# Order of the last value product and the rope scores between latent attention heads

**Trace summary.** How to read it: one execution, slowest core, us unless ns; L and a number is a source line. 1 busy time by engine, 2 the same in 40 slices (tenths; PEclk the granted TensorE clock), 3 DMA queues, 4 the chain that set the end, 5 groups by cost and what they waited for, 6 DMA issues and landing times.

```text
span 2551.3 us, 33490 instructions
## 1 busy us (share of the span) xinstructions
PE 2478.6 (97%) x12202; PEld 2049.3 (80%) x12202; DVE 1514.1 (59%) x1983; ACT 868.7 (34%) x1291; POOL 756.7 (30%) x442
## 2 busy tenths in 40 slices
PE   8999999999999999999999989999999999999998
PEld 6777787787787888888888878788888888788887
DVE  7856674735557877777421573377677764633454
ACT  4232222223224554544100232165666652222121
POOL 3232232332333555555344412201000003222221
PEclk9999999999999999999999989999999999999999
DMA  5134243421423223223644211100000001111112
GB/s 182 42 116 140 99 149 109 136 78 50 165 98 116 99 99 131 99 101 135 234 174 147 82 44 34 58 1 18 8 8 8 9 9 60 34 41 33 40 43 74
DMA packets 54418, 210.71 MB, mean 83 GB/s; under 512 B 6420, under 2 KB 7700, under 8 KB 49082
## 3 DMA queue, kind: packets, MB, share of 16 engines
q1 hardware_dynamic: 50340, 194.92, 22.4%
q10 hardware_dynamic: 3990, 14.59, 1.6%
HBM read 173.30 MB, written 38.55 MB: 83 GB/s over the span
## 4 chain that ended last, share of the span: by engine, by line
PE 85%; DVE 9%; issue 3%; ACT 1%; DMA 1%; POOL 1%; DVEq 0%; ACTq 0%; SPq 0%; POOLq 0%
PE PS L736 38%; PE PS L1047 16%; PE PS L1076 9%; PE PS L1333 5%; PE PS L1265 4%; PE PS L1271 3%; PE PS L1307 2%; PE PS L906 1%; PE PS L941 1%; PE PS L1255 1%; DVE SC L2397 1%; PE PS L787 1%; PE PS L776 1%; PE PS L1487 1%; DVE PT L2883 1%
## 5 line engine op out<-in xcount | busy, mean ns | idle before, releaser
L736 PE MATMUL PS<-H,w_hl 128*128 128x512 f32 x4368 | 1032.1, 395 | 16.8 <-POOL w_hl L673 4.0
L736 PEld LDWEIGHTS PS<-H,w_hl 128*128 128x128 f32 x4368 | 818.4, 189 | 206.4 <-issue 23.7
L685 POOL CAST w_hl<-w_raw 128x1024 fp32r<-128x1024 f32 x138 | 154.7, 1121 | 1540.7 <-PE PS L736 962.5
L687 POOL TENSOR_TENSOR w_hl<-w_raw,w_hl 128x1024 fp32r<-128x1024 f32 x138 | 347.6, 2519 | 11.0
L1047 PE MATMUL PS<-BT,WS 128*128 128x512 f32 x1056 | 246.9, 389 | 0.0
L1076 PE MATMUL PS<-FFD,w_hl 128*128 128x512 f32 x1056 | 239.9, 389 | 0.1
L1047 PEld LDWEIGHTS PS<-BT,WS 128*128 128x128 f32 x1056 | 198.2, 188 | 41.6 <-issue 0.5
L1076 PEld LDWEIGHTS PS<-FFD,w_hl 128*128 128x128 f32 x1056 | 198.1, 188 | 41.7 <-DVEq L2520 0.5
L1047 PE MATMUL PS<-B,WS 128*128 128x512 f32 x792 | 190.9, 395 | 3.6 <-issue 3.6
L1047 PEld LDWEIGHTS PS<-B,WS 128*128 128x128 f32 x792 | 151.2, 191 | 35.7 <-issue 4.0
L692 POOL TENSOR_TENSOR WS<-w_raw,WS 128x512 fp32r<-128x512 f32 x88 | 140.0, 1601 | 73.3 <-ACT WS L1808 73.0
(11 more groups left out here) (350 smaller groups left out, 3101.3 us busy)
## 6 DMA issues: line engine op xcount, KB each, us to landing
w_raw<-in_units SPq DMA_DIRECT2D x186, 512.0 KB, 3.7
AW<-in_ada SPq DMA_DIRECT2D x48, 512.0 KB, 4.3
ff_part<-FFS SPq DMA_DIRECT2D x20, 1024.0 KB, 4.8
FFD<-ff_part SPq DMA_DIRECT2D x20, 1024.0 KB, 5.8
X<-in_x SPq DMA_DIRECT2D x8, 512.0 KB, 9.2
x_part<-SC SPq DMA_DIRECT2D x8, 512.0 KB, 2.6
X<-x_part SPq DMA_DIRECT2D x4, 1024.0 KB, 8.7
out<-X SPq DMA_DIRECT2D x16, 256.0 KB, 2.1
```

Of the source, the lines that this page charges most:

```text
L685: pool.tensor_copy(hi_part, raw).then_inc(w_hi, 1)
L687: pool.tensor_tensor(lo_part, raw, hi_part.bitcast(F32), ALU.subtract).then_inc(w_split, 1)
L736: mm = pe.matmul(PS[:, out_at + a:out_at + a + m], w(s, wp, w0 + k), src[:, o:o + m], start=(k == 0 and wp == 0 and xp == 0), stop=(k == k ...
```

**Starting point.**

- median of 3 runs: 2551.4 us (2547.67 to 2553.18)
- the profiled execution, its own time: 2553.08 us
- its span in the profile: 2551.3 us
- TensorE matmul, busy: 2478.6 us (97%)
- VectorE, busy: 1514.1 us (59%)
- ScalarE, busy: 868.7 us (34%)
- GpSimd, busy: 756.7 us (30%)
- granted TensorE clock, share of full: 0.991

**Reference program.**

```python
def dense_attention(q, k, v):
    scale = 1.0 / math.sqrt(QK_NOPE + QK_ROPE)
    s = jnp.einsum('bqhd,bkhd->bhqk', q, k).astype(jnp.float32) * scale
    p = jax.nn.softmax(s, axis=-1).astype(v.dtype)
    return jnp.einsum('bhqk,bkhd->bqhd', p, v)

def latent_attention(q, k_lat, v_lat, k_ctx, v_ctx):
    ...
    o = lax.map(lambda qblk: dense_attention(qblk, k_all, v_all), qb)
    ...

o_lat = latent_attention(q_l, k_l, v_l, k_c, v_c)
y_lat = (o_lat * jax.nn.silu(p_lat[..., pe_hi:])) @ mla_w_out[idx]
```

**Patch.** The three rope pieces of tile 1 are issued together, and their `sc_done`, which releases VectorE's `peak`, comes ahead of the old head's last value product instead of behind it. The wait for tile 0's exponential moves along with the value product. TensorE no longer counts `w_used` on a rope product; VectorE does so, behind `peak`, with a wait for the value product (`op_done`) ahead of the count. The arithmetic is the same.

```diff
-        def rope_scores(t, a, m, ends=False):
+        def rope_scores(t, a, m):
             base = 1536 * (t % 2)
             for kp_ in range(2):
                 mm = pe.matmul(PS[:, base + a:base + a + m], QPS[:, t * P:(t + 1) * P],
                                KPE[:, kp_ * TK + a:kp_ * TK + a + m], start=False, stop=(kp_ == 1))
-                if ends and kp_ == 0:
-                    mm.then_inc(w_used, 1)
             return mm
@@
             for a, m in PIECES:
-                if between and a == 1024:
-                    pe.wait_ge(ex_ready, h * 8 + 1)
-                    between()
-                mm = rope_scores(t, a, m, ends=between is not None and a == 1024)
+                mm = rope_scores(t, a, m)
             mm.then_inc(sc_done, 1)
+            if between:
+                pe.wait_ge(ex_ready, h * 8 + 1)
+                between()
@@
             latent_lo(h, 3)
             if not last:
                 peak(h + 1, 1)
+                v.wait_ge(op_done, h * 2 + 3)
+                v.sem_inc(w_used, 1)
             gated(h, 1)
```

**Effect.** Run time stayed within half a per cent, up by 0.2%.

The changed kernel took 2555.3 us (median of 13 runs, 2552.07 to 2557.45) against 2550.3 us for the kernel before (13 runs, 2546.64 to 2553.18). The ratio is 1.002, with a 95% interval of 1.0011 to 1.0028: slower by about 5 us. Its profiled execution took 2555.43 us, with a span of 2553.6 us and a granted clock of 0.99 over the whole.

The account below looks back on a forecast made before the run. At changes of head VectorE's queue was taken to bound TensorE, which is the bound elsewhere in the latent heads. Seven changes x 0.65 = about 4.6 us gained, giving 2546.8 us, range 2543.5 to 2550.5.

Parts of the forecast that it names:

- GpSimd gets its count about 1 us later, off the path: At a change of head: the count releasing GpSimd comes about 1 us later, without touching the critical path.
- nothing would give the gain back: Later in the latent heads: nothing gives the gain back, since TensorE is otherwise back to back.
- The gain from the rope pieces: At seven changes of head: value products no longer delay tile 1's last rope piece by 0.69 us; 0.65 us gained each.
- The value product behind the rope pieces: On TensorE at a change of head: it starts at most 0.4 us later, well ahead of the gate product needing it.
- The way to no gain that was named: VectorE at each change of head: two more issue gaps of 0.41 us eat 0.82 us against 0.69, giving about 2552.3 us.
- The 0.05 us that the forecast set aside for the added count: On VectorE at a change of head: the added count may take back some 0.05 us, an estimate.

**Why the prediction was wrong.**

The prediction was a gain of 4.6 us, to 2546.8 us, within 2543.5 to 2550.5. Measured were 2555.3 us against 2550.3, a loss of about 5 us.

**The main cause is an overlap of GpSimd's weight split with VectorE's scaling of tile 1's exponential.** In the kernel before, VectorE scaled 128 x 1280 values in 0.89 us; in the changed kernel this took 1.51 to 1.99 us at all seven changes of head, since GpSimd's subtraction of 2.4 us was then running, and it ended 0.67 to 0.69 us behind that subtraction every time, however long the two overlapped. TensorE's transposes wait for it: 12.5 us in all against 6.4. With the count that releases GpSimd moved behind the scaling, and the new order of TensorE kept, the scaling was back at 0.89 us and the kernel took 2543.9 us. With the count moved to VectorE alone, in the old order, the scaling was late in the same way and the kernel took 2557.8 us. By the time from one head's last value product to the next one's (55.52 us before, 55.90 changed, 54.77 with the count behind the scaling) the overlap costs 7 x 1.13 = 7.9 us, which eats the 5.3 us that the new order brings and 2.7 us more.

**The step that failed is the sentence that GpSimd gets its count about 1 us later, off the path, and with it that nothing would give the gain back.** Nothing waits for the split itself, and the count did come about a microsecond later. But the split shares something with the one VectorE operation that TensorE waits for. Before, its subtraction ended 0.27 to 0.84 us ahead of the scaling's start. The change moved the scaling up and the split back, so it used that margin up from both sides; the rows to see it were in the trace of before.

**The gain from the rope pieces was right in kind and near in size.** The forecast was 0.65 us for each change of head. The peak moved up as said (its wait for the rope piece fell from 1.42 to 0.74 us), and without the overlap the time per head fell by 0.75 us, with 6.4 us gained in all. The value product behind the rope pieces cost nothing that shows: TensorE's wait for the gate product that needs it, 2.2 us before, was gone.

**The way to no gain that was named, issue gaps of VectorE around the added wait and count, is not what happened.** In the new order, with the wait and one count left in place and only the count that releases GpSimd moved behind the scaling, the kernel took 2543.8 us against 2543.9 without them. The 0.05 us that the forecast set aside for the added count had no row behind it, and no run shows it. In the old order, with the count moved alone, TensorE's wait for the gate product did rise, from 2.2 to 3.7 us.

**What stays partly open is the second part of the loss, the 2.3 us beyond those 2.7.** In both profiles of the changed kernel the last 30 weighted-value products of the last head took 6.52 and 6.55 us, at a granted clock of 0.50 to 0.59 in their midst; in the kernel before, with the count moved behind the scaling and with the count moved alone, they took 3.85 us at 1.00. TensorE's waits ahead of them in that head, 1.09 and 1.48 us, are the same in the changed kernel and before. The 2.67 us close the sum (2.7 + 2.67 = 5.3 against 5.0 measured). The timed executions had a lower clock as well: its mean over the whole program was 0.9910 in those of the changed kernel and 0.9924 in 25 of the kernel before. Among those 25 the ones at 0.994 took 2548.3 us in the median and the ones at 0.992 took 2550.4, so that the difference is worth about 1.5 us, an estimate. Filling the waits of the last head with idle products brought the clock back to 1.00 in the profile and the mean to 0.9925, and the time fell by 1.4 us, from 2555.3 to 2553.9. That is inside the uncertainty of the times, but close to the 1.6 us by which the filling shortened the last head in the profiles, where it won back the 2.67 us and cost 1.1 itself. So a low clock in the timed executions is likely and its size is not settled. Why the clock falls in this kernel and not in the others was not found.

That the scaling's end follows the subtraction's, however long the two overlapped, agrees with the Trainium skill, "SBUF — State Buffer", section "SBUF: two separate sides", which says that GpSimd and certain VectorE operations share one pair of ports as an exclusive lock, and that the one that starts first keeps it for its whole instruction. The trace agrees on both sides: the scaling that started inside the subtraction ended 0.68 us behind it, and, with the count moved behind the scaling, a GpSimd cast that started 0.32 us inside the scaling took 1.46 us instead of 1.04 while the scaling kept its 0.89.

**What to carry to other kernels.**

A count that frees a buffer is also a starting signal: before it is moved, look at what the engine that it releases will then run beside. Where GpSimd and VectorE both work on SBUF, measure the margin between GpSimd's operation and the VectorE operations on the critical path (0.27 to 0.84 us here), and release GpSimd so that it falls beside operations that it does not slow. When a change has two halves, run each by itself: here TensorE's new order, with the count out of the way, was worth 6 us, and the count moved alone cost 7.

**What the runs showed of the hardware.**

- A VectorE operation held up by GpSimd shows no idle time in front; its own duration grows. The scaling from SBUF to SBUF grew from 0.89 to as much as 1.99 us (2.02 with the count moved alone), and stayed at 0.89 where GpSimd was not ahead of it. It ended 0.67 to 0.69 us behind GpSimd's subtraction whether the two had overlapped for 0.83 or for 1.30 us, so the two did not share the time between them. The low parts, which read one operand from PSUM, took 1.61 us for three under the same GpSimd subtraction and 1.62 us without it.
- A count in VectorE's queue behind the scaling released GpSimd 0.23 to 0.32 us after the scaling had started, well ahead of its end 0.89 us after the start.
- TensorE's granted clock in one short stretch of the last head was 1.00 in the kernel before and 0.55 to 0.59 in the changed one, though TensorE's instructions there and its waits of 1.09 and 1.48 us ahead of them were the same.
